# Five changes of order in an eight-core decoder trunk: first loads, index products, brackets, retention steps, turned rows

**Trace summary.** One profiled execution on the slowest core, in us unless ns is written; L12 is line 12 of the kernel. 1 busy time (PEld: TensorE's weight loads), 2 busy tenths in 40 slices (PEclk: granted clock), 3 DMA queues, 4 the chain that ended last, 5 costly groups with the idle time before them and its releaser, 6 DMA issues.

```text
span 2685.8 us, 47635 instructions; the slowest of 8 cores (2657.9 to 2685.8 us)
## 1 busy us (share of the span) xinstructions
PE 2254.5 (84%) x14844; PEld 1136.6 (42%) x14844; DVE 1761.7 (66%) x3168; ACT 1217.2 (45%) x1872; POOL 550.5 (20%) x1045
## 2 busy tenths in 40 slices
PE   5984444666777699999999798898998989999999
PEld 3543312434444444444444343443443434444444
DVE  2768898878766543556656676676775773665557
ACT  2656787878777624311112543343443456111210
POOL 1542343322333300000000122222222220000000
PEclk9986555878889899999999899999999999999999
DMA  7312301333335392121242034647356464112203
GB/s 144 121 57 63 81 15 32 64 63 63 64 64 89 55 205 42 32 33 32 32 63 55 26 116 135 142 126 181 108 134 144 126 143 70 32 32 33 47 1 130
DMA packets 114898, 214.64 MB, mean 80 GB/s; under 512 B 8832, under 2 KB 47232, under 8 KB 114656
## 3 DMA queue, kind: packets, MB, share of 16 engines
q0 software_dynamic: 57536, 98.36, 21.9%
q1 hardware_dynamic: 57120, 113.23, 13.1%
HBM read 252.37 MB, written 49.17 MB: 112 GB/s over the span
## 4 chain that ended last, share of the span: by engine, by line
PE 67%; issue 10%; DVE 8%; ACT 6%; DMA 5%; POOL 3%; DVEq 0%; ACTq 0%; POOLq 0%; SPq 0%
PE psall L1439 17%; PE psall L1465 16%; PE psall L1797 8%; PE psall L1901 4%; PE psall L1776 3%; DMA Wg<-w_ret_in 3%; PE psall L1332 2%; PE psall L385 2%; PE psall L758 2%; PE psall L735 2%; ACT junk L961 2%; PE psall L736 1%; ACT pT L922 1%; DMA stb<-st_in 1%; DVE stb L2126 1%
## 5 line engine op out<-in xcount | busy, mean ns | idle before, releaser
L1465 PE MATMUL psall<-W,U 128*128 128x512 bf16 (+1 forms) x2176 | 462.5, 379 | 0.0
L1439 PE MATMUL psall<-HQ,W 128*128 128x512 bf16 (+1 forms) x2560 | 461.9, 343 | 0.2 <-ACT R L1502 0.2
L1558 DVE SCALAR_TENSOR_TENSOR x<-psall,nrs,x 128x512 f32<-128x512 f32 (+1 forms) x544 | 404.2, 750 | 55.4 <-DVE x L1558 4.2
L1502 ACT ACTIVATE R<-psall 128x512 bf16<-128x512 f32 (+1 forms) x320 | 160.8, 521 | 612.5 <-PE psall L1439 611.3
L1537 DVE TENSOR_TENSOR U<-R 128x512 bf16<-128x512 bf16 (+1 forms) x320 | 116.2, 377 | 334.9 <-ACT R L1502 334.8
L1439 PEld LDWEIGHTS psall<-HQ,W 128*128 128x128 bf16 x2560 | 216.4, 98 | 248.5 <-issue 8.5
L1465 PEld LDWEIGHTS psall<-W,U 128*128 128x128 bf16 (+1 forms) x2176 | 204.6, 99 | 245.3 <-issue 7.2
L1134 DVE TENSOR_SCALAR_CACHE_REDUCE junk<-acc,b_mid 128x640 bf16<-128x640 f32 (+6 forms) x168 | 237.3, 1413 | 32.4 <-POOL b_mid L1006 11.7
L961 ACT ACTIVATE junk<-acc,b_mid 128x768 bf16<-128x768 f32 (+6 forms) x168 | 228.7, 1362 | 37.9 <-POOL b_mid L1016 22.1
L758 PE MATMUL psall<-Vall,pT 128*128 128x129 bf16 x1088 | 96.3, 236 | 84.1 <-ACT pT L922 60.9
L922 ACT ACTIVATE pT<-psall 128x1024 bf16<-128x1024 f32 (+1 forms) x144 | 139.0, 970 | 42.6 <-PE psall L736 28.5
(11 more groups left out here) (292 smaller groups left out, 3629.6 us busy)
## 6 DMA issues: line engine op xcount, KB each, us to landing
stb<-st_in SPq DMA_DIRECT2D x64, 512.0 KB, 4.9
r_s<-stb SPq DMA_DIRECT2D x64, 512.0 KB, 3.1
W<-w_mlp_in POOLq DMA_DIRECT2D x16, 1024.0 KB, 15.0
W<-w_mlp_out POOLq DMA_DIRECT2D x16, 1024.0 KB, 10.9
xs<-x_p SPq DMA_DIRECT2D x16, 512.0 KB, 4.9
x<-x_p SPq DMA_DIRECT2D x16, 512.0 KB, 9.4
RT<-rot SPq DMA_DIRECT2D x16, 512.0 KB, 6.7
y_p<-x SPq DMA_DIRECT2D x16, 512.0 KB, 2.6
```

Source lines behind the costliest of these rows:

```text
L1439: last = pe.matmul(k.ps[u % 4][:, 0:n], lhsT=k.W1[w1_slot(l, fg)][:, kc, ffc * 128:(ffc + 1) * 128], rhs=k.HQ[:, kc, t0:t0 + n], start=(kc ...
L1465: return pe.matmul(k.ps[4 + (fg * 34 + c * 2 + half) % 4][out_part(c, half), :], lhsT=k.U[fg % 2][:, j, cols(c)], rhs=k.W2[fg % 3][:, j, h ...
L1558: v.scalar_tensor_tensor(out=half_of(k, c, half), in0=k.ps[4 + u % 4][out_part(c, half), :], scalar=k.nrs[0:n, c:c + 1], in1=half_of(k, c, ...
```

**Old kernel.**

- median of 3 runs: 2686.08 us
- the profiled execution's own time: 2686.86 us
- its span on core 4, the slowest: 2685.8 us (all cores: 2657.9 to 2685.8 us)
- busy: TensorE (PE), VectorE (DVE), ScalarE (ACT), GpSimd (POOL): 84%, 66%, 45%, 20%
- chain that ended last, shares: PE 67%, issue 10%, DVE 8%, ACT 6%, DMA 5%, POOL 3%

**Reference program.**

```python
# layer 0: indexer-sparse attention
z = rms_norm(x, g) @ w_in                        # q, k, v, indexer q/k and head weights
idx = einsum('thd,sd->ths', qi, ki)              # 4 index heads of 64
score = where(causal, einsum('th,ths->ts', wi, relu(idx)), -inf)
_, sel = top_k(score, 256)                       # the 256 best keys of every query
logits = q.k * 128**-0.5 + rel_bias[t5_bucket(q_pos - k_pos)]
x = x + softmax(logits over sel) @ v @ w_out
x = x + square(relu(rms_norm(x, g) @ w1)) @ w2   # MLP, 4096 wide

# layer 1: retention, 4 heads, key 256, value 512, chunks of 128
q, k, v, gate = split(rms_norm(x, g) @ w_in);  q, k = rotate(q), rotate(k)
o = (q k^T * decay) v + (q * q_decay) S          # S: state, 256 x 512
S = chunk_decay * S + (k * k_decay)^T v
x = x + (rms(o) * silu(gate)) @ w_out
x = x + square(relu(rms_norm(x, g) @ w1)) @ w2
```

**Modification.**

1. First loads: the two small bias loads go ahead of all others on their queue, and the one-hot table ahead of the weights on the other; the sum on VectorE waits for these two alone; the loads of row tiles 1 to 3 wait until weight pieces 1 to 3 have landed.
2. Index products of the sample rows: the 8 matmuls go one at a time behind the scoring units 2 to 9, and VectorE's steps on their result go behind the first masks.
3. Brackets: both reductions of a tile are done in one slot (20 and 21) and GpSimd's part in slots 21 and 22, where it was in slots 20 to 23 and after slot 23.
4. Retention: ScalarE casts the state of sample s in step s, where it did so one step ahead; the sums of the samples' outputs go ahead of the sample's state update on TensorE and VectorE.
5. Turned rows of the second MLP's start: four PSUM banks in turn, where it was two.

```diff
+    sp.dma_start(out=k.rb32[:], in_=k.d_relb.rearrange("o (k h) -> (o k) h", h=8)).then_inc(*E.bias_in[0].up(0))
+    sp.dma_start(out=k.r31[:], in_=k.d_relb[:, 248:256].partition_broadcast(32)).then_inc(*E.bias_in[1].up(0))
     load(0)
...
     sp.dma_start(out=k.cst[:], in_=k.d_cst).then_inc(*E.cst_in.up(0))
-    sp.dma_start(out=k.rb32[:], in_=k.d_relb.rearrange("o (k h) -> (o k) h", h=8)).then_inc(*E.bias_in.up(0))
-    sp.dma_start(out=k.r31[:], in_=k.d_relb[:, 248:256].partition_broadcast(32)).then_inc(*E.bias_in.up(1))
-    sp.dma_start(out=k.qkg[:], in_=k.d_qkg.partition_broadcast(128)).then_inc(*E.bias_in.up(2))
+    sp.dma_start(out=k.qkg[:], in_=k.d_qkg.partition_broadcast(128)).then_inc(*E.bias_in[2].up(0))
     sp.dma_start(out=k.PT[:], in_=k.d_ptab.partition_broadcast(128)).then_inc(*E.s_pt.up(0))
     for c in range(1, 4):
+        sp.wait_ge(*E.win_in[c](0))
         load(c)
...
 def proj_pool(k):
...
     wsrc = k.d_w_att_in.rearrange("(kc p) n -> p kc n", p=128)
+    g.dma_start(out=k.oneh[:], in_=k.d_oneh).then_inc(*E.oneh_in.up(0))
     g.dma_start(out=k.Win[:, 0:2, :], in_=wsrc[:, 0:2, :]).then_inc(*E.win_in[0].up(0))
-    g.dma_start(out=k.oneh[:], in_=k.d_oneh).then_inc(*E.oneh_in.up(0))
     for i in range(1, 4):
...
 def bias_dve(k):
     v, E = k.nc.vector, k.E
-    v.wait_ge(*E.bias_in.last())
+    v.wait_ge(*E.bias_in[0](0))
+    v.wait_ge(*E.bias_in[1](0))
     v.tensor_tensor(out=k.rbd[:], in0=k.rb32[:], in1=k.r31[:], op=ALU.subtract).then_inc(*E.bias_w.up(0))
...
     v.tensor_tensor(out=k.rbl[:], in0=k.rbd[:], in1=k.rbh[:], op=ALU.subtract).then_inc(*E.bias_w.up(2))
-    v.tensor_scalar(out=k.gqs[:], in0=k.qkg[:, 0:128], scalar1=128.0 ** -0.5, scalar2=None, op0=ALU.mult).then_inc(*E.p_gq.up(0))
     v.wait_ge(*E.cst_in(0))
     v.tensor_copy(out=k.identb[:], in_=k.identf).then_inc(*E.ident.up(0))
+    v.wait_ge(*E.bias_in[2](0))
+    v.tensor_scalar(out=k.gqs[:], in0=k.qkg[:, 0:128], scalar1=128.0 ** -0.5, scalar2=None, op0=ALU.mult).then_inc(*E.p_gq.up(0))
     ch = k.dve_chain
...
     last.then_inc(*E.s_ht.up(0))
-    for u in score_units(0):
+    for i, u in enumerate(score_units(0) + score_units(1)):
         score(u)
-    pe.wait_ge(*E.wix_in(0))
-    pe.wait_ge(*E.s_hts(0))
-    for kc in range(8):
-        last = pe.matmul(k.ps[1][0:NS, 0:324], lhsT=k.hTS[:, kc, :], rhs=k.Wix[:, kc, :], start=(kc == 0), stop=(kc == 7))
-    last.then_inc(*E.s_zi.up(0))
-    for u in score_units(1):
-        score(u)
+        if i == 2:
+            pe.wait_ge(*E.wix_in(0))
+            pe.wait_ge(*E.s_hts(0))
+        if 2 <= i < 10:
+            kc = i - 2
+            last = pe.matmul(k.ps[1][0:NS, 0:324], lhsT=k.hTS[:, kc, :], rhs=k.Wix[:, kc, :], start=(kc == 0), stop=(kc == 7))
+            if kc == 7:
+                last.then_inc(*E.s_zi.up(0))
     pe.wait_ge(*E.s_wr(0))
...
     pe.transpose(pb[:, 8 * NS:9 * NS], k.kid[:].rearrange("p d i -> p (d i)"), k.identb[0:NS, 0:NS]).then_inc(*E.s_qt.up(0))
-    pe.wait_ge(*E.s_qs.last())
     for n, it in SLOTS:
         gs = gslot(n, it)
+        if gs == 1:
+            pe.wait_ge(*E.s_qs.last())
         if it == 0:
...
             if n > 1:
-                act.wait_ge(*E.c_mid[0](n - 1, NBIS - 1))
+                act.wait_ge(*E.c_cnt[0](n - 1, NBIS - 1))
         act.activation(out=k.junk[0][:, 0:N], in_=k.acc[s][:, 0:N], func=AF.Sign, bias=k.b_mid[:, s:s + 1], scale=-1.0,
...
                 gather_v(b + 2)
-        if it == NBIS - 1 and n + 1 < NPH:
-            for b in PAIRS[n + 1]:
-                range_small(b)
+        if it in (21, 22) and n + 1 < NPH:
+            range_small(PAIRS[n + 1][it - 21])
         if (n, it) == (NPH - 1, 0):
...
     v.tensor_copy(out=k.hTS[:].rearrange("p k t -> p (k t)"), in_=k.ps[0]).then_inc(*E.s_hts.up(0))
-    for u in score_units(0):
-        accumulate(u)
-    query_split()
-    for u in score_units(1):
+    for u in score_units(0) + score_units(1):
         accumulate(u)
...
         range_mx(b)
-    query_evac()
     masks(0)
+    query_split()
     for n, it in SLOTS:
...
         count(n, it)
+        if gs == 0:
+            query_evac()
         if 0 <= gs - SBIS_AT < NBIS:
...
         flag(n, it)
-        if it >= 20 and n + 1 < NPH:
-            (range_lo if it % 2 == 0 else range_mx)(PAIRS[n + 1][(it - 20) // 2])
+        if it in (20, 21) and n + 1 < NPH:
+            range_lo(PAIRS[n + 1][it - 20])
+            range_mx(PAIRS[n + 1][it - 20])
         for b in seq_at(gs, IDX_AT):
...
     def gain_turn(c):
-        if c >= 10:
-            pe.wait_ge(*E.n_ev[3](c - 2))
+        if c >= 12:
+            pe.wait_ge(*E.n_ev[3](c - 4))
+        elif c >= 10:
+            pe.wait_ge(*E.r_res(3, 15, c - 10))
         else:
             pe.wait_ge(*(E.r_ogt(3, S_CHUNK) if c == 8 else E.r_sa(3, 3)))
-        norm_pe(k, 3, c, 4 + c % 2)
+        norm_pe(k, 3, c, 4 + c % 4)
...
     def up(fg):
...
             for c in turn_groups(ti):
-                norm_evac(k, 3, c, 4 + c % 2)
+                norm_evac(k, 3, c, 4 + c % 4)
         if fg == 1 and u - 20 < NT:
...
                 outproj(h, s - 1, 2)
+            if cc == 3:
+                sample_out(h, ti)
             sample_state(h, s)
...
                     norm_pe(k, 3, c, 2 + c % 2)
-            if cc == 3:
-                sample_out(h, ti)
             if cc in (0, 2) and ti < 3:
...
         vg_evac_s(h)
-        sample_cast(h, 0)
         vg_evac(h, 0)
...
             state_cast(h, s)
+            sample_cast(h, s)
             for c in early_turns(h, s):
...
                 vg_evac(h, s + 1)
-                sample_cast(h, s + 1)
             og_evac(h, s)
...
                 add(h, s - 1, 2)
-            sample_state(h, s)
             if cc == 3:
                 sample_add(h, ti)
+            sample_state(h, s)
             if h == 3 and s == 11:
...
     E.gn_in = dma_event(nc, "gn_in", range(4))
-    E.bias_in = dma_event(nc, "bias_in", range(3))
+    E.bias_in = dma_slots(nc, "bias_in", [[0]] * 3)
     E.oneh_in = dma_event(nc, "oneh_in", [0])
```

**Predicted.** No one resource was taken to bound the kernel; TensorE paces projection, MLPs and retention. Terms 12 + 6 + 7 + 12 + 5 + 3 = 45 us gave 2641 us, stated as 2643 us for returning waits, range 2625 to 2664 us.

**After the run.** The edit saved 0.51% of the run time.

The changed kernel takes 2671.44 us (median of 9 runs, 2667.38 to 2837.1), beside 2686.08 us before (9 runs). The ratio is 0.9949, with a 95% interval of 0.9933 to 0.9965: faster by half a per cent, 15 us, where 43 us were forecast. In some runs the cores of a die ran at a lower clock and finished late (called disturbed here); the medians count all runs, hence the far highest time, while the ratio leaves the disturbed ones out, and without them the medians are 2683.0 and 2670.1 us.

The account below looks back on a forecast made before the run.

Parts of the forecast that it names:

- Start: Before the projection: small loads first hide the bias products; weights bind, landing at about 30 us; 12 us less.
- Index products: Between projection and attention: one 7.43 us block of index products is spread under the scoring pipelines; 6 us taken.
- Brackets: In attention: VectorE waits 11.7 us at six pair changes; the slots are also bound elsewhere, so 7 us.
- Casts: Retention, head ends: ScalarE's wait for late state holds TensorE 11.6 us and delays next weights' issue; 12 us gained.
- Sums first: In retention: sums taken first save about half of the 10.0 us TensorE waits on them; 5 us.
- Turned rows in four banks: Start of the second MLP: four banks take the 2.6 us of waits for the evacuation; 3 us in the sum.
- strongest way to no gain: In retention: weights land at varying times, casts hold ScalarE ahead of value and gate copies; loses 10 us, time 2670 us.

**Why the prediction was wrong.**

The main cause of the measured 15 us (2686.08 to 2671.44 us, ratio 0.9949) is one of the moved pieces: ScalarE casts a sample state in its own step, where it did so one step ahead. At the end of heads 1 to 3 the state lands late, while the next head's weights are loading (up to 11.8 us after its issue on the slowest core, where the median is 4.1 us). ScalarE had stood at this cast (15.4 us in all on that core), with the copy of the transposed outputs behind it in its stream and TensorE waiting for that copy. The steps from chunk 14 to chunk 15 fell from 14.06, 12.80 and 12.56 us to 9.66, 9.73 and 9.73 us. With this move alone undone they came back to 14.05, 12.87 and 11.79 us and the kernel took 2678.9 and 2680.5 us, 7.5 and 9.1 us more (two runs only, set against a median from another group of runs). On the mean of the cores, in one execution of each, the move is worth less: retention took 682.0 us before, 672.1 us as changed and 676.7 us with it undone. So the cast gave 4.6 us of that stage's 9.9 us; the other 5.3 us are those of the sums taken first, which lost 4.9 us again at the end of head 4.

The forecast of 2643 us failed because it added gains at places where another wait stood close behind the one taken away. Its parts sum to 45 us and the mean core gained 7.6 us; 15.7 of the 37 us between them were missed at the start. By step:

- **Start: forecast 12 us faster, measured 3.7 us slower.** This is the step that failed worst. The prediction had the small loads start the bias products early, which they did (6.4 us, mean of the cores, where it was 19.3 us), and then had the weights land and bind at about 30 us. The last piece landed at about 41.5 us (mean of the cores), so the figure was too low, but it did not set the start either: in the variant with the earliest start TensorE waited at most 2.4 us on a core for a piece. The prediction passed over the new wait of row tiles 1 to 3 for the weights. Tile 1 now reached ScalarE at 36.0 us on core 1 (38.1 us on the mean, 29.6 us before), and VectorE's copies of the bias tables and ScalarE's copy of the turned tile 0 stand behind tiles 1 and 2 in their streams. With that wait taken away the projection started at 40.7 us, and with the wait kept but these copies put ahead of tiles 1 and 2 at 35.3 us, beside 45.2 us as changed and 41.4 us before; the latter kernel took 2666.8 us, the lowest time measured. The Trainium skill (PSUM — Partial Sum Buffer, Engine vs sequencer instructions) says that the queues of ScalarE, VectorE and GpSimd are strictly first in, first out; the trace agrees: tile 0, turned at 29.03 us, was copied at 41.12 us, behind the squares of tiles 1 and 2.
- **Index products: forecast 6 us, measured 2.8 us.** The end of the projection to the first count shrank by 4.3 us (38.9 to 34.6 us). VectorE's copy of their results moved into the first slot, which grew from 3.6 to 5.1 us. The term was too large, since the work on the products was moved and not removed. No run undoes this piece alone, so that it made the whole of this gain is argued from the stages.
- **Brackets: forecast 7 us, measured under 1 us.** The forecast had them release six pair changes. VectorE's wait for GpSimd went (11.4 us on core 2), but TensorE, with the attention of the pair before, paces the slots around the change. On the mean of the cores the last slot of pair 2 shrank from 9.2 to 5.4 us, the slot into which a second reduction moved grew from 3.4 to 5.1 us, a slot early in the next pair grew from 5.5 to 6.4 us, and the last slot of pair 3 grew from 9.1 to 9.7 us. With the brackets alone put back, attention took 734.5 us where it was 734.2 us.
- **Casts: forecast 12 us, measured 10.3 us in the steps themselves, about 4.5 us in retention as a whole.** The mechanism was right, the size was not: with the move undone 9.6 us came back in the steps, but 3.2 us went from the other steps of the heads and some 2 us from the way between them. That all 12 us would shift the next weights' arrival too was not quite so: between the last gate product of a head and the next head's first one TensorE takes 25.3, 25.3 and 25.5 us where it was 24.8, 24.3 and 24.6 us.
- **Sums first: forecast 5 us, measured 1.8 us gained in the heads' other steps and 4.9 us lost at the end of head 4.** The forecast priced the two retention moves apart. With the casts one step ahead as before, the steps from chunk 0 to chunk 14 took 513.3 us, 5.0 us less than the 518.3 us before, as forecast; with the late casts they took 516.5 us, since the sums now wait for the cast. And it gave the last step no cost. The sums wait for the gate of the chunk. In steps 3, 7 and 11 TensorE has the next chunk's products ahead of them; in the last step it has none, and with the state product and the turned rows now behind the sums it stood for 3.2 us. Putting the last step's sums back took the stretch from 21.2 to 17.3 us; putting the cast first there, which was my first explanation, left it at 20.7 us with the same wait.
- **Turned rows in four banks: forecast 3 us, measured 2.7 us** (65.5 to 62.8 us), and TensorE's 2.6 us of waits for the copies of these rows are gone. No run undoes this piece alone.

The sum by these parts (attention's +0.8 us is the first slot's +1.5, counted with the index products, and -0.7 for the brackets) is +3.7 - 2.8 - 0.7 - 10.3 + 2.5 - 1.8 + 4.9 - 2.7 = -7.2 us, of 7.6 us that the mean core gained. The slowest core, which is the metric, gained about twice that, since the cores' times lie closer together (12.2 and 12.7 us from the mean to the slowest before, 7.6 us after). Why the spread fell was not settled. The casts are not most of it: with them one step ahead again it is 8.8 us (9.2 and 8.4 us in two runs), and none of the six variants had more (6.9 to 8.8 us).

The forecast's strongest way to no gain, that the casts would hold ScalarE in the middle steps and retention would lose 10 us, did not come about: retention gained 9.9 us. A smaller relative of it did, the 3.2 us for which the late casts held up the sums.

**What to carry to other kernels.**

Before a term is added to a sum, look for what ends next at the same place: here a wait of 11.4 us on VectorE (core 2) turned into waits for TensorE, and at the last step of a head two releasers ended within 0.22 us of each other. Read every new wait in a diff against the whole stream of each engine that needs the data, not only its first user: a load that is late without harm for its own tile can hold an unrelated copy behind it. Two moves in one loop are not priced apart: the late cast took 3.2 of the 5.0 us that the sums alone would have given. A step moved forward in a loop is to be checked in the first and the last turn, where the work that covered it is missing.

**What the runs showed of the hardware.**

In the last stretch of retention the granted clock fell as well. The stretch after the last gate product, core 2, before and as changed (length, then busy time of PE, PEld, DVE, ACT and POOL, granted clock, DMA share, GB/s):

```profile
2188.00:2198.00 10.00, 6.50 (x52) 3.26 (x53) 5.50 (x9) 3.92 (x7) 0.78 (x2) 1.00 1.15 250
```

```profile
2184.00:2199.00 15.00, 11.05 (x53) 4.88 (x54) 4.89 (x8) 3.39 (x7) 2.97 (x5) 0.61 1.01 213
```

The granted clock is 1.00 (2.4 GHz) before and 0.61 as changed, so part of that stretch ran at the lower level of 1.2 GHz, and the eight output products took 3.35 us where they took 1.89 us. From the last gate product to the second MLP the mean clock was 1.00 on five cores and 0.80 to 0.94 on three before, and 0.73 to 0.86 on all eight as changed. The Trainium skill (TensorE: Matmul & The Clock Gate, Part 1, What's actually happening) calls the lower clock the default that activity releases; a fall behind the idle 3.2 us fits that, but no run shows that these 3.2 us alone make it. With the last sums put back TensorE waits 0.16 us for them, and still the clock was 0.80 to 0.81 on cores 0 to 3 and 1.00 on cores 5 to 7. The same instructions took 18.3 to 18.7 us on the former and 15.7 us on the latter, so the lower clock by itself cost some 3 us of this stretch, an estimate from these two groups of cores.

The same code at the start gave projection starts from 43.0 to 47.4 us on the eight cores, and means of 44.7 to 47.6 us in the five executions whose start is that of the changed kernel. A difference of 2 us in the mean start is within what one execution can show. The kernel before has one such profile (41.4 us), below all five.
